# Head loads reordered, and the Pool input one token tile later, in a layer on eight cores

### What is the reference?

```python
h = _rmsnorm(x, norm_mix_pre[l])
proj = h @ w_in[l]                       # 1024 x 2048: q, k, v, u of 512 columns each
q, k, v, u = ...
q = _rope(q, cos, sin)
k = _rope(k, cos, sin)
o_attn = _diff_attention(q, k, v, lam)   # causal; 4 heads, two softmaxes each
o_attn = _rmsnorm(o_attn, subln_gain[l]) * (1.0 - lam_init)
o_pool = _multiscale_pool(u, w_pool, pool_scale)   # window means of 2, 4, 8, 16 tokens minus u, times w_pool
mixed = concatenate([o_attn, o_pool], axis=-1) @ w_out[l]
x = x + _rmsnorm(mixed, norm_mix_post[l])
...                                      # cross-attention and MLP
```

### What was edited?

The Pool input (`U_AFTER`) and what follows it move from tile 3 to tile 4. At the head the first weight chunk goes first, tiles 0 and 1 are loaded and split in halves, and the first key projections alternate between tiles 0 and 1 at every weight chunk. Six warm-up steps are added. Tile loads 2, 3 and 4 move ahead in the queue; the split of tile 2, the rotation of the queries and the copies of keys 2 move ahead of the last weight's split.

```diff
-Q_AFTER, U_AFTER = 2, 3
+Q_AFTER, U_AFTER = 2, 4
...
-WARM_UP = 14
+WARM_UP = 20
...
+def x_half(t, n):
+
+    return 2 * n + t + 1 if t < 2 else 2 * t + n + 1
...
                     if what > W_V:
-                        sp.wait_ge(w_lo_done, KD * what)
+                        sp.wait_ge(w_lo_done, KD * (W_K + 1 if what == W_Q else W_Q + 1))
...
+                first_w_load(0)
+                half_load(0, 0)
                 sp.dma_start(gain_mix_pre[:], a["norm_mix_pre"]).then_inc(gain_in, 16)
-                tile_load(0)
-                for k in range(KD):
-                    if k == KD // 2:
-                        tile_load(1)
-                    sp.dma_start(w_raw[W_K][:, k], a["w_in"][W_K][:, k]).then_inc(first_w_in[k], 16)
+                half_load(1, 0)
+                for k in range(1, KD // 2):
+                    first_w_load(k)
+                half_load(0, 1)
+                half_load(1, 1)
+                for k in range(KD // 2, KD):
+                    first_w_load(k)
+                w_load(W_V)
                 row_load(("key", 0))
                 table_load(0)
-                w_load(W_V)
+                tile_load(2)
...
                 row_load(("key", 1))
                 table_load(1)
-                tile_load(2)
                 w_load(W_Q)
                 row_load(("key", 2))
                 table_load(2)
+                tile_load(3)
...
-                tile_load(3)
-                w_load(W_U)
                 row_load(("key", 3))
                 table_load(3)
+                tile_load(4)
+                w_load(W_U)
...
-                x_split(0)
+                act.wait_ge(x_half_in[0], 16)
+                x_split_half(0, 0)
                 act.wait_ge(gain_in, 16)
-                w_split(W_K, range(KD // 2))
-                x_split(1)
+                w_split(W_K, (0,))
+                act.wait_ge(x_half_in[1], 16)
+                x_split_half(1, 0)
+                w_split(W_K, range(1, KD // 2))
...
                 w_split(W_K, range(KD // 2, KD))
+                w_split(W_V)
                 row_square(("key", 0))
-                w_split(W_V)
                 for t in range(TAIL):
                     if t == Q_AFTER:
                         w_split(W_Q)
                         row_square(("key", t))
+                    if t == Q_AFTER + 1:
+                        row_square(("key", t))
                     if t == U_AFTER:
                         w_split(W_U)
-                        row_square(("key", t))
-                    if 1 <= t:
+                    if t == U_AFTER + 4:
+                        act.wait_ge(y_mm, 1)
...
+                    if 2 <= t:
                         x_split(t + 1)
                     if t == Q_AFTER + 1:
+                        k_high(t - 1)
                         for r in range(2):
                             q_high(r)
...
-                    if 1 <= t:
+                    if 1 <= t and t != Q_AFTER + 1:
                         k_high(t - 1)
...
                     if t == 0:
+                        x_split(2)
                         row_square(("key", 1))
...
                     if t == U_AFTER:
                         w_low(W_U)
+                    if t == Q_AFTER + 1:
                         dve.wait_ge(small_in, 16 * 7)
                         dve.wait_ge(q_mm, KD)
                         for r in range(2):
...
-                    if t == Q_AFTER + 1:
-                        for r in range(2):
-                            q_low(r)
...
+                    rotate_key(t)
+                    if 1 <= t <= FIRST_GAP:
+                        k_low(t - 1)
+                    if t == Q_AFTER + 1:
+                        for r in range(2):
+                            q_low(r)
...
-                for ks in (range(KD // 2), range(KD // 2, KD)):
+                for k in range(KD):
                     for t in range(2):
-                        project(t, W_K, k_bank(t), k_mm, ks)
+                        project(t, W_K, k_bank(t), k_mm, (k,))
...
                     if t == U_AFTER:
                         pool_input()
-                    if t == 6:
+                    if t == U_AFTER + 3:
...
```

More of the change, by code:

```diff
@@ L343, in build @@
         x_raw_in, x_raw_1_in, x_row_in = sem("x_raw_in"), sem("x_raw_1_in"), sem("x_row_in")
+        x_half_in = [sem(f"x_half_in{t}") for t in range(2)]
         tables_in = [sem(f"tables_in{b}") for b in range(2)]
@@ L448, in tile_load, with half_load, first_w_load @@
                 def tile_load(t):
-                    if t > 1:
-                        sp.wait_ge(x_lo_done, 2 * t)
-                    sp.dma_start(raw_rows(t), a["xT"][t]).then_inc(x_raw_1_in if t == 1 else x_raw_in, 16)
+                    sp.wait_ge(x_lo_done, 2 * t)
+                    sp.dma_start(raw_rows(t), a["xT"][t]).then_inc(x_raw_in, 16)
+                def half_load(t, n):
+                    ks = X_HALVES[n]
+                    landed = (x_raw_1_in if t else x_raw_in) if n else x_half_in[t]
+                    sp.dma_start(raw_rows(t)[:, ks], a["xT"][t][:, ks]).then_inc(landed, 16)
+                def first_w_load(k):
+                    sp.dma_start(w_raw[W_K][:, k], a["w_in"][W_K][:, k]).then_inc(first_w_in[k], 16)
                 def table_load(t):
@@ L498, in _ @@
                 for t in range(4, TILES):
-                    tile_load(t)
+                    if t > 4:
+                        tile_load(t)
                     row_load(("key", t))
@@ L631, in row_square, with x_split_half @@
                     square(STAT[what], x_row, x_row)
+                def x_split_half(t, n):
+                    ks = X_HALVES[n]
+                    act.activation(x_hi[x_buffer(t)][:, ks], raw_rows(t)[:, ks], ACT.Copy).then_inc(x_hi_done, 1)
                 def x_split(t):
[L634 to L637, removed]
+                    act.wait_ge(x_raw_in, 16 * t)
                     if t == TILES - 1:
                         act.wait_ge(scores_mm, A_CHUNKS)
-                    elif t >= 2:
+                    else:
                         act.wait_ge(v_mm, t - 1)
-                    for ks in X_HALVES:
-                        act.activation(x_hi[x_buffer(t)][:, ks], raw_rows(t)[:, ks], ACT.Copy).then_inc(x_hi_done, 1)
+                    for n in range(2):
+                        x_split_half(t, n)
                 def q_high(r):
@@ L743, in _ @@
                 act.activation(minus_half[:], ones[:, :HEADS], ACT.Copy, scale=-0.5).then_inc(const_done, 1)
-                x_split(0)
+                act.wait_ge(x_half_in[0], 16)
+                x_split_half(0, 0)
                 act.wait_ge(gain_in, 16)
-                w_split(W_K, range(KD // 2))
-                x_split(1)
+                w_split(W_K, (0,))
+                act.wait_ge(x_half_in[1], 16)
+                x_split_half(1, 0)
+                w_split(W_K, range(1, KD // 2))
+                act.wait_ge(x_raw_in, 16)
+                x_split_half(0, 1)
+                act.wait_ge(x_raw_1_in, 16)
+                x_split_half(1, 1)
                 w_split(W_K, range(KD // 2, KD))
+                w_split(W_V)
                 row_square(("key", 0))
-                w_split(W_V)
                 for t in range(TAIL):
@@ L754, in _ @@
                         row_square(("key", t))
+                    if t == Q_AFTER + 1:
+                        row_square(("key", t))
                     if t == U_AFTER:
                         w_split(W_U)
-                        row_square(("key", t))
-                    if 1 <= t:
+                    if t == U_AFTER + 4:
+                        act.wait_ge(y_mm, 1)
+                        for g in range(GROUPS):
+                            done = act.activation(y_hi[:, g], ps[:, 6 + g // 2, g % 2 * TOK:(g % 2 + 1) * TOK],
+                                                  ACT.Copy, scale=pool_scale[:, g:g + 1])
+                        done.then_inc(y_hi_done, 1)
+                    if 2 <= t:
                         x_split(t + 1)
                     if t == Q_AFTER + 1:
+                        k_high(t - 1)
                         for r in range(2):
@@ L782, in _ @@
                         act.activation(lam_exp[:], lam_dot[:], ACT.Exp).then_inc(lam_exp_done, 1)
-                    if t == 5:
+                    if t == U_AFTER + 2:
                         act.wait_ge(pool_in, 32)
                         act.activation(pw_hi, pw_raw, ACT.Copy).then_inc(pw_hi_done, 1)
-                    if t == 6:
+                    if t == U_AFTER + 3:
                         act.wait_ge(pooled_step, 3)
                         act.activation(d_hi, pooled.rearrange("p g r n -> p g (r n)"), ACT.Copy).then_inc(d_hi_done, 1)
[L789 to L794, removed]
                     gap(t, W_K)
@@ L975, in own_low, with x_low_half @@
                                       ).then_inc(own_lo_done, 1)
+                def x_low_half(t, n):
+                    ks = X_HALVES[n]
```

(45 more changed lines are left out.)

### What did one profiled run look like?

How to read it: one execution, slowest core, us unless ns; L and a number is a source line. 1 busy time by engine, 2 the same in 40 slices (tenths; PEclk the granted TensorE clock), 3 DMA queues, 4 the chain that set the end, 5 groups by cost and what they waited for, 6 DMA issues and landing times.

```text
span 612.8 us, 8685 instructions; the slowest of 8 cores (604.5 to 612.8 us)
## 1 busy us (share of the span) xinstructions
PE 590.8 (96%) x3496; PEld 523.7 (85%) x3496; DVE 370.6 (60%) x539; ACT 309.0 (50%) x507; POOL 34.9 (6%) x83
## 2 busy tenths in 40 slices
PE   6999699999999999998999999999999999999996
PEld 6888598888888887787898999988899998998994
DVE  3678536655666568587836875655774554645624
ACT  4588422343655545665754673644654634435422
POOL 0004000100000010000000210001000100000001
PEclk8999989999999999998999999999999999999999
DMA  8995314322233232221568465251376355454301
GB/s 219 315 298 186 112 40 159 133 85 75 71 107 112 74 141 70 68 73 66 173 235 280 139 213 200 104 195 44 136 266 253 138 207 205 143 235 174 138 0 68
DMA packets 26455, 91.14 MB, mean 149 GB/s; under 512 B 7952, under 2 KB 8976, under 8 KB 19632
## 3 DMA queue, kind: packets, MB, share of 16 engines
q1 hardware_dynamic: 26416, 90.60, 43.0%
HBM read 89.54 MB, written 1.05 MB: 148 GB/s over the span
## 4 chain that ended last, share of the span: by engine, by line
PE 80%; DVE 7%; SPq 5%; DMA 4%; ACT 2%; issue 1%; POOL 0%; DVEq 0%; POOLq 0%; ACTq 0%
PE banks L151 23%; PE banks L152 23%; PE banks L153 23%; DMA x_raw<-in_xT 4%; PE banks L1494 3%; PE banks L1474 2%; PE banks L1484 2%; PE banks L1475 1%; ACT e_b L685 1%; SPq L446 1%; SPq L482 1%; DVE w_lo L968 1%; DVE banks L1077 1%; PE banks L1451 1%; DVE e_b L1100 1%
## 5 line engine op out<-in xcount | busy, mean ns | idle before, releaser
L1238 DVE TENSOR_TENSOR ring_lo<-raws,ring_hi 128x2048 fp32r<-128x2048 f32 x52 | 117.6, 2288 | 34.8 <-ACT ring_hi L739 34.8
L151 PE MATMUL banks<-w_lo,x_hi 128*128 128x512 f32 x256 | 102.9, 402 | 4.0 <-DVE w_lo L968 4.0
L153 PE MATMUL banks<-w_hi,x_lo 128*128 128x512 f32 x256 | 100.9, 394 | 0.0
L152 PE MATMUL banks<-w_hi,x_hi 128*128 128x512 f32 x256 | 100.8, 394 | 0.0
L739 ACT ACTIVATE ring_hi<-raws 128x2048 fp32r<-128x2048 f32 x52 | 97.9, 1914 | 4.3 <-DMA raws<-in_stream 2.2
L151 PE MATMUL banks<-hT_lo,ring_hi 128*128 128x256 f32 x304 | 86.0, 283 | 0.0
L153 PE MATMUL banks<-hT_hi,ring_lo 128*128 128x256 f32 x304 | 86.0, 283 | 0.0
L152 PE MATMUL banks<-hT_hi,ring_hi 128*128 128x256 f32 x304 | 86.0, 283 | 0.0
L151 PEld LDWEIGHTS banks<-w_lo,x_hi 128*128 128x128 f32 x256 | 48.8, 191 | 13.7 <-issue 4.1
L151 PEld LDWEIGHTS banks<-hT_lo,ring_hi 128*128 128x128 f32 x304 | 58.3, 192 | 0.6
L152 PEld LDWEIGHTS banks<-hT_hi,ring_hi 128*128 128x128 f32 x304 | 58.3, 192 | 0.6
(11 more groups left out here) (219 smaller groups left out, 1156.9 us busy)
## 6 DMA issues: line engine op xcount, KB each, us to landing
raws<-in_stream SPq DMA_DIRECT2D x52, 1024.0 KB, 5.2
x_raw<-in_xT SPq DMA_DIRECT2D x16, 512.0 KB, 4.5
x_row<-in_x SPq DMA_DIRECT2D x16, 512.0 KB, 4.4
keys_raw<-in_w_in SPq DMA_DIRECT2D x12, 512.0 KB, 9.5
keys_raw<-in_w_in SPq DMA_DIRECT2D x8, 256.0 KB, 8.9
own_raw<-in_own_xT SPq DMA_DIRECT2D x4, 288.0 KB, 12.5
own_rows<-in_own_x SPq DMA_DIRECT2D x1, 1024.0 KB, 8.8
x_row<-in_mem SPq DMA_DIRECT2D x2, 512.0 KB, 3.2
```

The costliest lines, as they stand in the source:

```text
L151: pe.matmul(out, w_hi, x_lo, start=start, stop=False)
L152: pe.matmul(out, w_hi, x_hi, start=False, stop=False)
L153: return pe.matmul(out, w_lo, x_hi, start=False, stop=stop)
L1238: dve.tensor_tensor(ring_lo[ring_slot(j)], raws[raw_slot(j)], f32(ring_hi[ring_slot(j)]), ALU.subtract).then_inc(ring_lo_done, 1)
```

### How fast was the old version?

| | us |
|---|---|
| time, median of 3 runs | 614.52 (614.04 to 614.62) |
| time of the profiled execution | 614.8 |
| its span on the slowest core, core 3 | 612.8 |
| spans of cores 0 to 7 | 604.8, 606.9, 607.3, 612.8, 607.5, 604.5, 608.5, 609.4 |
| TensorE (PE) busy on core 3 | 590.8 (96%) |
| VectorE (DVE), ScalarE (ACT) busy | 370.6 (60%), 309.0 (50%) |
| DMA packets, share of 16 engines' span | 43.0% |

### What happened to the run time?

Change in run time: -1.1%.

The changed kernel took 608.21 us (median of 5 executions, 606.66 to 682.47) beside 614.52 us before (613.66 to 615.89). Two of its five executions lost tens of us to a low clock on one die and are left out of the comparison; the other three took 606.66, 607.02 and 608.21 us. The ratio is 0.9887, with a 95% interval of 0.9857 to 0.9917: 5 to 9 us less, 6.9 us at the middle. The forecast was 604 us, 600.5 to 609.5.

What follows compares the result with a forecast made beforehand. TensorE bounds the kernel, 590.8 of 612.8 us busy on the slowest core. Core 3 wins 3.4 + 8, about 11 us, core 5 only 2 to 3; spans near 600 to 603 plus about 2 us give 604 us, range 600.5 to 609.5.

Steps and rivals of the forecast that it cites:

- The main cause: Pool input, core 3: the 5.53 us wait for the queries' low part and the low clock after it, about 8 us.
- the head: Start of the kernel: earlier first projection and a clock that no longer falls, 3.4 us on core 3, 2 to 3 on core 5.
- the start at 9.4 us without idle time: First projection matmul: 20 warm-up steps end at about 9.4 us, when the first operands are expected split; 1.4 us won.
- The clock's part: After the warm-up: without idle time the granted clock no longer falls to 0.50; about 2 us won.
- The way named for the other side: Reordered queue brings tile 4 or the last weight late; TensorE waits some 10 us, low clock, about 617 us; slower: chance 0.06.

### Why was the prediction right, and which of its terms was too large?

**The main cause was named rightly.** The kernel became faster mainly because TensorE, on the core that ended last, no longer waits for the queries ahead of the Pool input. On that core (core 3) it had waited 5.53 us for the low part of the queries and then run at a granted clock of 0.50, its lower level of 1.2 GHz. The forecast put this at 8 us, and said that two projections moved ahead of the Pool input would cover the wait. Measured from the last query matmul of high by high parts to the transposes of tile 4's keys, the same work took 51.8 us on that core before and 43.8 us after, without a wait: 8.1 us of the 9.9 us by which its span fell. On the eight cores this stretch took 44.5 to 51.8 us before and 43.7 to 43.8 after. The two executions of these rows differ by 7.8 us in time (614.8 and 607.02), the ratio of all compared executions gives 6.9 us.

**Why the queries were late.** Tile 4's load stood in SyncE's queue behind five broadcast loads of 32 to 64 KB. In the kernel before, core 3, DMA issues with KB each and us to landing, then a stretch in which these were under way and the one in which tile 4 came (busy us and instructions of TensorE's matmuls, its weight loads, VectorE, ScalarE and GpSimd, then granted clock, DMA share, GB/s):

```profile
x_raw<-in_xT SPq DMA_DIRECT2D x1, 512.0 KB, 15.4
...
sub_gain<-in_subln_gain SPq DMA_DIRECT2D x1, 64.0 KB, 14.8
lam_in<-in_lambda_q SPq DMA_DIRECT2D x1, 32.0 KB, 9.5
```

```profile
57.00:64.00 7.00, 7.00 (x34) 5.79 (x33) 6.30 (x12) 2.49 (x4) 0.74 (x2) 1.00 0.11 26
64.00:69.00 5.00, 5.00 (x28) 4.23 (x27) 1.10 (x4) 0.01 (x1) 0.00 (x0) 1.00 0.64 225
```

From 57 to 64 us the DMA engines were busy 0.11 of the time at 26 GB/s, and tile 4 landed at 69 us; ScalarE's split of it waited 8.63 us, and the copies of the queries stood behind that split. The other cores of the same execution bear this out: tile 4 took 15.4, 12.8 and 11.3 us to land on cores 3, 7 and 6, where TensorE waited 5.5, 3.2 and 2.3 us for the queries, and 8.6 to 10.4 us on the other five, where it waited 0.6 us or less. On all eight it landed 1.2 to 2.1 us after the last of the broadcasts.

Experiments on two other chips tried the parts. With tile 4's load alone moved ahead of the broadcasts, TensorE waited at most 0.5 us for the queries on any core of either chip; on one of them, with the load in its old place and only the head of the kernel changed, three cores waited 2.6 to 3.4 us. With the Pool input moved by one tile and the engines' orders changed, but under the old head and the old queue, the wait was gone as well, and 1.0 us at one core's next keys was left. So each is enough for this wait, and the change has both; the move by one tile was not tried without the engines' new orders. Neither was timed on a chip at full clock, and neither gave a gain in time clear of noise where it was run (ratios 0.9984 and 0.9996, with intervals that take in 1).

**The term that was too large is the head.** By the head is meant the first weight chunk loaded first, tiles 0 and 1 in halves, and 20 warm-up steps. The forecast gave it 3.4 us on core 3 (1.4 from an earlier start at 9.4 us, 2 from a clock that no longer falls) and 2 to 3 us on core 5. The queries began 2.0 us earlier on core 3 and 0.4 us earlier on core 5, and between 0.3 us later and 3.0 us earlier on all eight.

The step that failed is the start at 9.4 us without idle time. On core 3 the first projection began at 10.42 us instead of 10.86, 0.44 us of the 1.4. The forecast scaled 5.92 us for 14 warm-up steps to 20, but the 20 steps ended at 7.1 us (core 7) to 8.6 us (core 3), since the later steps of a warm-up are shorter (on core 7, 6 or 7 of its matmuls started in a us up to 4 us, 10 or 11 from there on), while the first operands were ready only at 9.0 to 11.2 us. TensorE stood idle 0.8 to 3.4 us ahead of the first projection, and on some cores the clock still fell, as core 6 shows after (stretch, busy us, matmuls, granted clock, DMA share, GB/s):

```profile
8.00:12.00 4.00, 0.84 (x4) 1.00 0.97 305
12.00:16.00 4.00, 4.00 (x12) 0.57 0.99 207
```

The clock's part was about right on core 3 and couldn't be had on core 5. From 8 to 16 us the granted clock rose to 1.00 on cores 2, 3 and 4 (0.69, 0.61 and 0.79 before), and there the queries began 2.0 to 3.0 us earlier. On core 5 it was 1.00 already before, and the first projection began at 8.98 us instead of 8.89, which already lay ahead of the 9.4 us expected: the forecast gave that core a gain that its own rows before didn't offer. From 8 to 32 us the DMA engines were busy 0.97 to 1.02 of the time on every core, before and after, and core 5 waited for weights four times, 2.9 us in all.

On another chip the kernel with the new head alone took 1.0013 times what it did before (0.9987 to 1.0039). On a third, the old head put back under the rest of the change took 615.64 us beside 617.93 before (no interval); the whole change wasn't run there, so the head's share of a gain is not known.

**Why the time came out above the forecast.** The forecast had all cores near 600 to 603 us; they came to 601.5 to 604.5. Core 5 had neither the wait nor, as it turned out, a gain at the head: 604.5 us before and after, and it set the end of the traced execution. It reached tile 4's transposes 1.1 us earlier and lost as much behind them, where the cores of either kernel differ by up to 1.5 us. That makes most of the 3 to 4 us between the forecast of 604 us and the executions compared, at 606.66 to 608.21; the range, up to 609.5 us, had room for them. The way named for the other side, a late tile 4 or last weight and a new wait of 10 us, didn't come: no core waited between the queries and tile 4's transposes.

**What the gain depends on.** On another chip the changed kernel gained less, a ratio of 0.9955 (0.9933 to 0.9976), 2.8 us. There, in the traced execution of the kernel before, the four slowest cores waited at most 0.5 us for the queries; the two slowest ran them at a granted clock of 0.81 in 12.08 us instead of 10.66. The low clock is not the whole reason: the four other cores ran the queries in 10.66 us and waited 1.3 us at most; on them tile 4 landed after 7.9 to 10.8 us. In the traces there the slowest cores gain more by earlier queries (0.5 to 2.3 us) than in the stretch behind them (0.2 to 0.5 us), and no run separates which loads or orders bring the queries forward. That this is why the gain is smaller there is argued from one trace of each kernel, not shown by a run. The cause of the gain on the first chip rests on the eight cores' rows before and after; the runs elsewhere showed which edits take the wait away.

### What carries over to other kernels?

Look at every core, not at the slowest alone: what a wait costs the program is bounded by the next slowest core, and only the part that this one has too comes on top. When a compute engine waits on a copy, follow the copying engine's order back to what blocked it; here it was a tile that wasn't needed yet, loaded behind small broadcasts, and either loading it earlier or putting other matmuls ahead of the wait (with the engines' orders to match) was enough. Before a term is given to a core, look in that core's own rows whether it has the loss: before the change the low clock at the head stood on six of the eight cores, and not on core 5, which set the end after it.

### What did the runs show of the hardware?

Five broadcast loads of 192 KB in all left the queue at some 26 GB/s for 7 us, and a 512 KB load behind them took 15.4 us to land (8.6 to 12.8 us on the other seven cores), where the quickest tile load of that core between 20 and 100 us took 3.3 us. Of the 650 packets of those 7 us, 582 were under 512 B. The Trainium skill, DMA: Bandwidth & Descriptors, "Why small descriptors are slow (HBM only)", lays the slowness of small descriptors to fixed costs of each packet and descriptor; here the DMA engines were busy only 0.11 of the time, so this trace puts most of the loss elsewhere, and no run here shows where.

The same program was granted 1.00 of TensorE's clock between 300 and 400 us on all cores of one chip, and 0.91 to 0.98 on two others; in a stretch on the third chip it was 0.81. The Trainium skill, TensorE: Matmul & The Clock Gate, Part 1, tells of a peak-current limiter that takes a die to 13/16 of the clock once three of its cores run dense matmuls; the 0.81 agrees. Its advice to budget that for sustained dense matmuls on all cores doesn't fit the first chip's 1.00 with all eight cores at work.
